# Cross attention: first scores inside the query projection, softmax read from PSUM, head pairs interleaved

## What was changed

The queries are scaled when they are copied, so the scaling pass of the scores is gone; maximum and exponent read the scores in PSUM. The scores of heads 0 and 1 are issued in the middle of the second chunk of the query projection, after the first chunk's copy. The heads then go in pairs: two turns, two scores (of the next pair), two values. The outputs of the heads go to different banks (`cross_bank`), and the output projection waits for each block by itself.

```diff
+        def cross_bank(h, b):
+            return sco[:, b, 0:SEQ] if h == XA_HEADS - 1 else lin[:, 2 * ((h + 1) % 2) + b, 0:SEQ]
...
# TensorE
-            t_logit_free = Tally(logit_free, ahead=2)
+            t_exp = Tally(exp_done, ahead=2)
-            t_pv = Tally(pv_done, ahead=2)
+            t_pv = Tally(pv_done, ahead=4)
...
+            def cross_scores(h):
+                if t_exp.due():
+                    pe.wait_ge(exp_done, t_exp.value())
+                for t in range(NT):
+                    for b in range(2):
+                        last = mm(sco[:, h % 2, t * SEQ:(t + 1) * SEQ], xa_qT[:, 2 * h + b, t * P:(t + 1) * P], xa_kT[:, 2 * h + b, :],
+                                  start=b == 0, stop=b == 1)
+                last.then_inc(logit_full, 1)
+            def cross_turn(h):
+                pe.wait_ge(p_done, t_p.next())
+                for t in range(NT):
+                    for k in range(NT):
+                        last = nc.tensor.transpose(trp[:, h % 2, k * SEQ + t * P:k * SEQ + (t + 1) * P],
+                                                   Pn[:, h % 2, t, k * P:(k + 1) * P], ident[:, :])
+                last.then_inc(pt_full, 1)
+            def cross_values(h):
+                pe.wait_ge(pt_done, t_pt.next())
+                for b in range(2):
+                    if t_pv.due():
+                        pe.wait_ge(pv_done, t_pv.value())
+                    for k in range(NT):
+                        last = mm(cross_bank(h, b), xa_v[:, k, 256 * h + P * b:256 * h + P * b + P], PT[:, h % 2, k, :],
+                                  start=k == 0, stop=k == NT - 1)
+                    last.then_inc(pv_full, 1)
...
-            def linear_columns(srcT, chunks, between=None):
+            def linear_columns(srcT, chunks, between=None, inside=None):
...
+                        if c == 1 and blk == 2 and inside is not None:
+                            inside()
...
-                linear_columns(xT, 2)
-                pe.wait_ge(proj_done, t_proj.n + 2)
-                attend([...])
-                pe.wait_ge(pv_done, t_pv.n + 2)
-                output_linear(mixT)
+                def first_scores():
+                    pe.wait_ge(proj_done, t_proj.n + 1)
+                    for h in range(2):
+                        cross_scores(h)
+                linear_columns(xT, 2, None, first_scores)
+                first = t_pv.n + 4
+                for h in range(0, XA_HEADS, 2):
+                    for n in range(2):
+                        cross_turn(h + n)
+                    if h == 0:
+                        pe.wait_ge(proj_done, t_proj.n + 2)
+                        for n in range(2):
+                            cross_scores(2 + n)
+                    for n in range(2):
+                        cross_values(h + n)
+                output_linear(mixT, stored={b: (pv_done, first + b + 1) for b in range(KD)})
...
# ScalarE
+            def cross_exponents(h):
+                act.wait_ge(smax_done, t_smax.next())
+                for t in range(NT):
+                    last = nc.scalar.activation(S1[:, h % 2, t, 0, :], sco[:, h % 2, t * SEQ:(t + 1) * SEQ], ACT.Exp, bias=negmax[:, h % 2, t:t + 1],
+                                                accum_out=rowsum[:, h % 2, t:t + 1])
+                last.then_inc(exp_done, 1)
...
-                evacuate_columns(xa_qT, range(2))
-                attend(XA_HEADS, lambda h: 2 * (h + 1), 0)
+                scale = (D // XA_HEADS) ** -0.5
+                evacuate_columns(xa_qT, (0,), scale)
+                for h in range(2):
+                    cross_exponents(h)
+                evacuate_columns(xa_qT, (1,), scale)
+                for h in range(0, XA_HEADS, 2):
+                    for n in range(2):
+                        cross_turned(h + n)
+                    if h == 0:
+                        for n in range(2):
+                            cross_exponents(2 + n)
+                    for n in range(2):
+                        cross_outputs(h + n)
...
# VectorE
-            def attend(n_units, scale):
+            def cross_attention():
                 def maxima(h):
-                    bank = logit_items[0] % 2
-                    logit_items[0] += 1
                     dve.wait_ge(logit_full, t_logit.next())
-                    V.tensor_scalar(S1[:, h % 2, :, 0, :], sco[:, bank, :].rearrange("p (t k) -> p t k", t=NT), scale, None,
-                                    ALU.mult).then_inc(logit_free, 1)
-                    dve.wait_ge(logit_free, t_logit_free.next())
-                    V.tensor_reduce(negmax[:, h % 2, :], S1[:, h % 2, :, 0, :], AX.X, ALU.max, negate=True).then_inc(smax_done, 1)
+                    V.tensor_reduce(negmax[:, h % 2, :], sco[:, h % 2, :].rearrange("p (t k) -> p t k", t=NT), AX.X, ALU.max, negate=True).then_inc(smax_done, 1)
...
+                for h in range(0, XA_HEADS, 2):
+                    for n in range(2):
+                        maxima(h + n)
+                    for n in range(2):
+                        normalised(h + n)
```

More of the change, by code:

```diff
@@ L344, in build @@
         rope_done = sem("rope_done")
-        logit_full, logit_free = sem("logit_full"), sem("logit_free")
+        logit_full = sem("logit_full")
         smax_done, exp_done, p_done = sem("smax_done"), sem("exp_done"), sem("p_done")
@@ L643, in _ @@
             lin_items = [0]
-            logit_items = [0]
             pairs_done = [0]
@@ L793, in await_transposes @@
                 pe.wait_ge(tr_done, tr_items[0])
-            def scores(parts):
-                for o in parts:
-                    b = logit_items[0] % 2
-                    logit_items[0] += 1
[L799 to L834, removed]
@@ L1264, in memory_attention @@
                 await_transposes()
-                linear_columns(xT, 2)
-                pe.wait_ge(proj_done, t_proj.n + 2)
-                attend([([[(xa_qT[:, 2 * h + b, :], xa_kT[:, 2 * h + b, :]) for b in range(2)]],
-                         [(2 * h + b, 0, P, [xa_v[:, k, 256 * h + P * b:256 * h + P * b + P] for k in range(NT)]) for b in range(2)])
-                        for h in range(XA_HEADS)])
-                pe.wait_ge(pv_done, t_pv.n + 2)
-                output_linear(mixT)
+                def first_scores():
[14 more added lines that the diff above has]
+                output_linear(mixT, stored={b: (pv_done, first + b + 1) for b in range(KD)})
             def moe(layer):
@@ L1631, in unit_turns, with cross_turned, cross_outputs @@
                     nc.scalar.activation(unit_PT[:, e, 0:384], trp[:, e, 0:384], ACT.Copy).then_inc(unit_PT_done, 1)
[L1633 to L1659, removed]
+            def cross_exponents(h):
[4 more added lines that the diff above has]
+                last.then_inc(exp_done, 1)
+            def cross_turned(h):
+                act.wait_ge(pt_full, t_pt.next())
+                nc.scalar.activation(PT[:, h % 2, :, :].rearrange("p k q -> p (k q)"), trp[:, h % 2, :],
+                                     ACT.Copy).then_inc(pt_done, 1)
+            def cross_outputs(h):
+                for b in range(2):
+                    act.wait_ge(pv_full, t_pv.next())
+                    nc.scalar.activation(mixT[:, 2 * h + b, :], cross_bank(h, b), ACT.Copy).then_inc(pv_done, 1)
             def ffn():
@@ L1768, in mixer_ab, with evacuate_columns @@
                 evacuate_transposes(mixT[:, 0:4, P:2 * P])
-            def evacuate_columns(dst, chunks):
+            def evacuate_columns(dst, chunks, scale=1.0):
                 for c in chunks:
@@ L1776, in evacuate_columns @@
                     nc.scalar.activation(dst[:, 4 * c:4 * c + 4, :].rearrange("p a b -> p (a b)"),
-                                         lin[:, pair:pair + 2, :].rearrange("p a b -> p (a b)"), ACT.Copy).then_inc(proj_done, 1)
+                                         lin[:, pair:pair + 2, :].rearrange("p a b -> p (a b)"), ACT.Copy, scale=scale).then_inc(proj_done, 1)
             def mla():
@@ L1967, in _ @@
             t_act, t_pe = Tally(act_for_vec), Tally(pe_for_vec)
-            t_logit, t_logit_free = Tally(logit_full), Tally(logit_free)
+            t_logit = Tally(logit_full)
             t_exp, t_pt = Tally(exp_done), Tally(pt_full, ahead=2)
@@ L2138, in attend_pairs, with normalised @@
                 store(count - 1)
-            def attend(n_units, scale):
+            def cross_attention():
                 def maxima(h):
-                    bank = logit_items[0] % 2
-                    logit_items[0] += 1
                     dve.wait_ge(logit_full, t_logit.next())
-                    V.tensor_scalar(S1[:, h % 2, :, 0, :], sco[:, bank, :].rearrange("p (t k) -> p t k", t=NT), scale, None,
-                                    ALU.mult).then_inc(logit_free, 1)
-                    dve.wait_ge(logit_free, t_logit_free.next())
```

(5 more changed lines are left out.)

## The program it belongs to

```python
def mem_cross_attention(x, mem, wq, wkv, wo):
    B, S, D = x.shape                                # 1, 256, 1024
    M = mem.shape[1]                                 # 256
    q = (x @ wq).reshape(B, S, XA_HEADS, XA_HEAD)    # 4 heads of 256
    kv = (mem @ wkv).reshape(B, M, 2, XA_HEADS, XA_HEAD)
    k, v = kv[:, :, 0], kv[:, :, 1]
    s = jnp.einsum('bqhd,bmhd->bhqm', q, k).astype(jnp.float32) * (XA_HEAD ** -0.5)
    pr = jax.nn.softmax(s, axis=-1).astype(v.dtype)
    o = jnp.einsum('bhqm,bmhd->bqhd', pr, v)
    return o.reshape(B, S, D) @ wo
    ...
        h = layer_norm_2(DN_ALPHA * h + mix, ln1_g[layer], ln1_b[layer])
        xa = mem_cross_attention(h, mem, xa_wq[layer], xa_wkv[layer], xa_wo[layer])
        h = layer_norm_2(DN_ALPHA * h + xa, ln2_g[layer], ln2_b[layer])
        ff = hier_moe(h, moe_w_group[layer], ...)
```

## Where the time went without the edit

| what | value |
|---|---|
| median of 3 runs | 3239.84 us |
| the profiled execution: its time, its span | 3229.17 us, 3227.0 us |
| TensorE matmul busy | 3106.0 us, 96% of the span |
| VectorE, ScalarE, GpSimd busy | 740.8 us, 485.3 us, 99.0 us |
| mean granted clock of TensorE | 0.984 |
| DMA, mean over the span | 218 GB/s |
| first cross attention, from the end of the query projection to the output projection | 1904.77 to 1927.81 us |

### Its profile

How to read it: one execution, slowest core, us unless ns; L and a number is a source line. 1 busy time by engine, 2 the same in 40 slices (tenths; PEclk the granted TensorE clock), 3 DMA queues, 4 the chain that set the end, 5 groups by cost and what they waited for, 6 DMA issues and landing times.

```text
span 3227.0 us, 34043 instructions
## 1 busy us (share of the span) xinstructions
PE 3106.0 (96%) x13734; PEld 1844.0 (57%) x13734; DVE 740.8 (23%) x1695; ACT 485.3 (15%) x863; POOL 99.0 (3%) x48
## 2 busy tenths in 40 slices
PE   8999999999999999899999998999999997999997
PEld 4567755777557765577658664444445665444443
DVE  2610014001140014400266213111112413111112
ACT  1300012000120002100021111111111302111111
POOL 1000000000000000000000000000001000000000
PEclk9999999999999999999999998999999998999999
DMA  7344453444534444244413425999997242999996
GB/s 282 105 156 156 144 153 114 161 157 135 165 102 147 155 143 149 92 156 150 147 34 131 157 97 210 420 422 422 422 421 299 102 161 79 406 422 422 422 422 273
DMA packets 245432, 702.75 MB, mean 218 GB/s; under 512 B 18651, under 2 KB 119513, under 8 KB 195923
## 3 DMA queue, kind: packets, MB, share of 16 engines
q1 hardware_dynamic: 244032, 699.46, 58.1%
q10 hardware_dynamic: 1299, 1.83, 0.2%
HBM read 698.36 MB, written 1.05 MB: 217 GB/s over the span
## 4 chain that ended last, share of the span: by engine, by line
issue 72%; PE 25%; POOL 2%; DVE 1%; ACT 0%; ACTq 0%; POOLq 0%; DVEq 0%
PE sco L659 12%; PE lin L659 10%; PE trp L659 2%; POOL roots L1959 2%; PE trp L1341 0%; PE trp L771 0%; ACT arena L1572 0%; DVE x L2028 0%; PE trp L1345 0%; DVE arena L2599 0%; POOLq L168 0%; DVE arena L2312 0%; DVE arena L2311 0%; DVE arena L2273 0%; DVE arena L2461 0%
## 5 line engine op out<-in xcount | busy, mean ns | idle before, releaser
L659 PE MATMUL lin<-ring,arena 128*128 128x512 f32 (+3 forms) x3628 | 1301.9, 576 | 12.2 <-ACT arena L1572 8.6
L659 PEld LDWEIGHTS lin<-ring,arena 128*128 128x128 f32 (+1 forms) x3628 | 555.2, 175 | 656.2 <-issue 625.6
L659 PE MATMUL sco<-arena,ring 128*128 128x256 f32 (+1 forms) x2836 | 620.0, 380 | 9.6 <-DVE arena L2556 9.0
L659 PEld LDWEIGHTS sco<-arena,ring 128*128 128x128 f32 x2836 | 540.5, 191 | 98.4 <-issue 16.8
L659 PE MATMUL sco<-ring,arena 128*64 128x512 f32 (+2 forms) x2132 | 460.2, 582 | 3.2 <-ACT arena L1831 1.7
L659 PEld LDWEIGHTS sco<-ring,arena 128*64 128x64 f32 (+1 forms) x2132 | 160.9, 141 | 298.7 <-issue 295.8
L659 PE MATMUL lin<-arena 128*64 128x256 f32 (+8 forms) x1504 | 268.8, 360 | 9.3 <-ACT arena L1845 2.3
L2198 DVE TENSOR_TENSOR arena<-arena,sco 128x256 f32<-128x256 f32 x88 | 37.1, 421 | 821.0 <-ACT arena L1670 821.0
L659 PEld LDWEIGHTS lin<-arena 128*128 128x128 f32 (+3 forms) x1504 | 155.2, 174 | 95.2 <-issue 71.1
L1959 POOL TENSOR_TENSOR roots<-roots 128x8 f32<-128x8 f32 x42 | 98.6, 2350 | 3121.7 <-DVE roots L2005 3092.2
L2617 DVE TENSOR_TENSOR arena<-arena,sco 128x512 f32<-128x512 f32 x32 | 22.0, 688 | 687.9 <-PE sco L659 687.9
(11 more groups left out here) (253 smaller groups left out, 1289.4 us busy)
## 6 DMA issues: line engine op xcount, KB each, us to landing
ring<-in_moe_w_gate SPq DMA_DIRECT2D x128, 1024.0 KB, 13.5
ring<-in_moe_w_up SPq DMA_DIRECT2D x128, 1024.0 KB, 16.8
ring<-in_moe_w_down SPq DMA_DIRECT2D x128, 1024.0 KB, 13.4
ring<-in_w_gate_up SPq DMA_DIRECT2D x88, 1024.0 KB, 5.1
ring<-in_w_down SPq DMA_DIRECT2D x44, 1024.0 KB, 4.9
ring<-in_w_in_a SPq DMA_DIRECT2D x20, 1024.0 KB, 6.9
ring<-in_xa_wkv SPq DMA_DIRECT2D x16, 1024.0 KB, 9.6
ring<-in_w_out SPq DMA_DIRECT2D x12, 1024.0 KB, 5.2
```

The costliest lines, as they stand in the source:

```text
L659: return nc.tensor.matmul(o, lhsT, rhs, start=start, stop=stop)
```

## Forecast, written ahead of the run

The prediction took TensorE to set the time where the change acts: 3239.8 us less 10.8 us of idle in two layers and 0.7 us of clock gives about 3228.3 us, range 3223 to 3234 us.

## Timing with the edit

About level: a run takes 0.4% less time than it did.

| | before | after |
|---|---|---|
| median, 20 runs each | 3239.72 us | 3230.49 us |
| range | 3228.54 to 3251.06 us | 3214.43 to 3232.47 us, one run of 3352.20 us left out |
| ratio, with its 95% interval | | 0.996 (0.9945 to 0.9975) |
| span and mean granted clock of the profiled execution | 3227.0 us, 0.984 | 3212.7 us, 0.985 |

The medians differ by 9.2 us, the ratio of the compared runs stands for 13 us (8 to 18 us), the two profiled executions differ by 14.3 us. The ratio agrees with the means (3239.3 us and 3226.3 us, 13.0 us apart).

A forecast was written before the change was run, and what follows sets the result against it.

The forecast's parts named there:

- TensorE is the bound there, and its idle time is the gain: Query projection and cross attention: TensorE sets the time; its idle falls from 6.0 to about 0.6 us a layer.
- the saved time passes through the experts: Experts after the attention: limited by loads, DMA share 1.01, but the loads start when later work frees slots, so move earlier.
- 5.4 us a layer: Cross attention: TensorE idle falls from 6.0 to about 0.6 us, 10.8 us in two layers.
- four waits, 6.0 us: First-layer attention: TensorE idles 1.11 us for the last query copy, 2.23 before head 0, 2.23 before head 1, 0.47 for outputs.
- both 2.23 us waits go: Before the transposes of heads 0 and 1: 6.9 us of projection behind the earlier scores cover about 4 us of softmax.
- most of the 1.11 us: Wait for the last query copy: the turns of heads 0 and 1, about 0.9 us, cover most of it.
- up to 0.5 us before the values of head 2: Values of head 2: a wait of up to 0.5 us expected, as ScalarE has a queue of copies there.
- 0.7 us back from the clock: Second-layer score matmuls at a lowered clock: 1.5 us that denser work may keep, counted as 0.7.
- The rival, a slower end by a lowered clock: Score and value work of two layers at half clock adds about 14 us over the gain, 3242 us; chance of slower 0.04.

## Afterwards

### Why the prediction was right on the time, and wrong in three of its steps

The forecast was 3228.3 us, from 5.4 us less in each of two layers and 0.7 us of clock; 3230.49 us was measured, from 3239.72 us. **The main cause of the gain is that TensorE no longer idles between the heads of the cross attention:** from the first query copy to the output projection it took 36.82 us before and 30.19 us after in the first layer, 38.29 and 30.20 us in the second. This is 14.7 us, and the profiled spans differ by 14.3 us. Two edits account for 5.1 of the 6.6 us of the first layer: with nothing but the earlier scores and VectorE's divisions of heads 0 and 1 ahead of the maximum of head 2, the stretch was 31.69 us.

That the forecast came within 2.2 us of the median is in part luck. It put the gain at 11.5 us, 3.2 us less than the two attention stretches gave back, while the medians showed only 9.2 us, likely because 12 of the 19 counted runs after had a mean clock of 0.979 or under. So a gain put too low met a median that showed less than the gain.

**TensorE is the bound there, and its idle time is the gain: right.** The five waits of the first layer, 1.11, 2.23, 2.23, 0.50 and 0.47 us, became two, 0.24 and 0.25 us, and the stretches shrank by as much and a little more.

**That the saved time passes through the experts, whose loads bind them: right.** The DMA's share was 0.00 in the output projection in both kernels, and 1.01 in the experts. The loads follow the freed slots, and these come earlier by what the attention saves: behind the first layer's experts the first query copy of the second layer started at 2636.07 us in place of 2643.16 us, 7.1 us earlier, where 6.6 us had been saved in the attention. The other 0.5 us is not accounted for.

**5.4 us a layer: too small, 6.6 us measured.** The sum counted four waits, 6.0 us, and left out the 0.50 us before head 2's turn. And a wait costs more than the bracket says. Back to back, groups of eight matmuls start 1.73 us apart (1916.93 and 1918.66 us in the rows below) though the row shows 1.89 us; before a wait the whole 1.89 us counts. By this estimate three waits fewer are worth another 3 x 0.16, about 0.5 us. With 6.54 - 0.49 = 6.05 us of idle time that makes 6.5 us of the 6.6 us.

**That both 2.23 us waits go because the first scores come earlier: wrong.** With the earlier scores alone, the wait before head 0's turn went but that before head 1's stayed at 2.23 us. VectorE runs its program in order, and the maximum of head 2 stood ahead of the division of head 1: it stood idle for 7.88 us, 7.5 us of them with the division ready to do, waiting for scores not yet computed. With maxima 0 and 1 and divisions 0 and 1 ahead of maximum 2, and no other edit, the stretch fell from 33.93 to 31.69 us. The trace of before allowed this to be seen: head 1's exponents end at 1912.18 us, but VectorE first waits for the scores of head 2, scales and reduces them, and divides head 1 only at 1915.77 us.

```profile
1911.99 0.19 ACT L1639 ACTIVATION_READ_ACCUMULATOR arena<-arena,small 128x1 f32 x1
...
1914.25 0.69 DVE L2146 TENSOR_SCALAR arena<-sco 128x512 f32<-128x512 f32 x1 [2.48 <-PE sco L659]
1914.98 0.69 DVE L2149 TENSOR_REDUCE small<-arena 128x2 f32<-128x512 f32 x1
...
1915.77 0.62 DVE L2160 TENSOR_SCALAR arena<-arena,small 128x256 f32<-128x256 f32 x2
...
1916.93 1.89 PE L659 MATMUL sco<-arena 128*128 128x256 f32 x8
...
1918.66 1.89 PE L659 MATMUL lin<-arena 128*128 128x256 f32 x8
```

The prediction took the second 2.23 us for the length of a softmax. In the whole change both waits did go, as it also puts both divisions of a pair ahead of the next pair's maxima, a part of the change to which the prediction gave no share.

**What each part is worth.** The parts are not additive:

- earlier scores: 2.9 us a layer alone, 2.0 us on top of the rest (without them the changed kernel took 32.17 us);
- maximum and exponent from PSUM: 1.2 us with the old order, nothing with the new (30.20 us with the scaling pass put back), as it then lies under the pair's scores and values;
- order by pairs with its free banks and block waits: 2.6 us behind the other two, 3.7 us without the PSUM reads (33.93 to 30.20 us). VectorE's order alone is 2.2 us of it; the rest is the turns of two heads over the query copy (0.68 to 0.24 us), the output projection's wait by block (0.47 us) and the 0.71 us before head 3, which the pairs cover. These three were not separated by runs, and VectorE's order without the earlier scores was not run.

Two of the prediction's guesses were close: "most of the 1.11 us" (0.24 us left) and "up to 0.5 us before the values of head 2" behind ScalarE's queue (0.25 us).

**0.7 us back from the clock: too small in the profiles, where 1.5 us came back, and the larger effect of the clock was not in the sum.** In the second layer before, the granted clock was 0.90 behind the waits and the stretch 1.5 us longer; after, it was 1.00. Eight profiles hold 16 such stretches. A loss of this kind shows in one of two stretches each of the kernel before (0.90), with the earlier scores alone (0.91) and of the change without the earlier scores (0.89), and in none of the ten others. That the waits bring it on is not shown: the kernel with the earlier scores and the PSUM reads had a wait of 1.50 us and no loss. The stronger effect sits ahead of the attention. Two profiles of the same changed kernel have spans of 3212.7 and 3229.2 us; the mixer ahead of the first cross attention, which the change leaves alone, ran at a clock of 0.83 and 0.81 in the second where it had 0.93 and 1.00 in the first, while the attention took 30.2 us in both. So the 9.2 us between the medians is less than the 14.3 us between the profiles most likely by which runs stood at a low mean clock (12 of the 19 after; for the 20 before no clock is recorded): a second set of runs gave 12.7 us, and at equal mean clock the difference is 10 to 15 us. Whether the change itself makes such runs more frequent stays open: 15 of 26 runs of the changed kernel had a mean clock of 0.979 or under, and 14 of 47 of the kernel before. The Trainium skill, "TensorE: Matmul & The Clock Gate", Part 1, says of the warm-up that the clock gate's observation runs free of the kernel's start, so that the same kernel shows a different number of matmuls at the low clock from run to run. The two profiles of one kernel differ in this way too, in the middle of the program and not at its start; that this is the reason is not shown.

**The rival, a slower end by a lowered clock, did not come.** It was that the low clock moves into busy matmuls. The attention ran at 1.00 in both layers of both profiles of the changed kernel. Its price, about 14 us for two layers at half clock, was too low by half: a layer has eight groups of eight score or value matmuls, 1.73 us each from start to start at full clock, so by this estimate half clock adds 13.8 us in each layer, about 28 us in two.

### What to carry to other kernels

When a bracket names an engine that was nearly idle, look at what that engine was itself waiting for: its program order may put work for the next item, whose input does not exist yet, ahead of work that is ready. Reordering it costs nothing and here was worth 2.2 us of 6.6 us a layer, once the first scores came earlier; shortening its instructions was worth 1.2 us before the reordering and nothing after. For an effect of 0.3 to 0.4%, compare the stretch in the traces and the runs at equal granted clock: three sets of 20, 31 and 16 runs of the same kernel before, not all on one chip, had medians of 3239.72, 3232.33 and 3239.01 us, 7.4 us apart at the widest.

### What the runs showed of the hardware

- The program on one core scattered by 30 us (3221.57 to 3251.38 us in 31 runs on one chip), and the longer runs had the lower mean granted clock (0.986 to 0.976). In the two profiles of the changed kernel, most of the difference arises in a stage of dependent small products in the mixer: there two score groups took 5.52 us together in one execution and 1.73 us each in another. First profile of the changed kernel, then the second:

```profile
1676.60 1.73 PE L661 MATMUL sco<-arena 64*128 64x256 f32 x8 [0.18 <-DVE arena L2394]
1678.51 1.73 PE L661 MATMUL sco<-arena 64*128 64x256 f32 x8 [0.19 <-DVE arena L2394]
```
```profile
1678.34 5.52 PE L661 MATMUL sco<-arena 64*128 64x256 f32 x16 [0.18 <-DVE arena L2394]
```

- VectorE's maximum over 128x512 float32 took 0.69 us from SBUF and 0.69 us from PSUM, so dropping the copy saved the whole pass and lost nothing. The Trainium skill, "VectorE: DVE Perf Modes", section "Why PSUM operands drop a tier", says that a float32 operand in PSUM holds VectorE to its basic rate. These rows are in accord with it, as the float32 reduction lost nothing against SBUF; they do not test it further.
- ScalarE's exponent of 128x256 took 0.47 us from PSUM and 0.49 to 0.51 us in place in SBUF.
